# FFN weights converted once to bf16 in DRAM, and streamed from there, in a hybrid decoder block on eight cores

## Chip, cores and metric

One Trainium2 chip, all 8 cores, each with its own 2048 tokens (2 sequences of 8192, four cores each). The metric is device time in microseconds of the slowest core.

## What is computed

A decoder block: RMS norm, one input projection, two mixers side by side (an HGRN2 gated recurrence with 8 heads, and a Mamba-2 SSD with 16 heads), an output projection, then a dense SwiGLU FFN. The FFN is what the change is about:

```
h   = rms_norm(x, pre_ffn_norm_w)                       # 2048 tokens x 2048 a core
hid = silu(h @ w_gate) * (h @ w_up)                     # 2048 x 5632
ff  = hid @ w_down                                      # 2048 x 2048
x   = x + rms_norm(ff, post_ffn_norm_w)
```

All weights arrive as float32; the kernel multiplies in bf16.

## The kernel before

Every core runs the same program on its tokens, in stages that each end in a barrier, at which SP waits for all transfers that were issued:

1. Prefix (0 to about 1920 us): to get the recurrent states at its start, a core reruns the state part of both mixers over three windows of 2048 earlier tokens. In each window `v_task` (v projection into `v_tmp`, weights in `wb[1]`) runs twice, each time with four `h_task` (forget gate projection, weights in `wb[0]`), then the SSD convolutions.
2. Norm and transpose of the core's own tokens; the HGRN stage (about 2080 to 2850), where `s1_task(h)` makes `qt` and `kt` of head h and `s2_task` runs the recurrence; the SSD stage (2850 to 3460), where `conv_chunk` writes `xTp` for each pair of heads j, and `stage_a` and `stage_b` read it.
3. Gates, mixing, output projection (3460 to 4395).
4. FFN (4395 to the end): four groups of 512 tokens. A group loads four x tiles in two rounds through the two buffers `xq0` and `xq1`, normalizes and transposes them into `h2`; does gate and up in 11 blocks of 512 columns; then down in 8 blocks of 256 columns (`db`), into `ff0` to `ff3`; then normalizes `ff`, adds x (loaded again into `xq0` and `xq1`, added on GpSimd) and stores y from the same buffer. The weight buffer `wr` has four slots. Gate and up take one each (pairs 0,1 and 2,3 in turn); a w_down block takes a pair.

All four groups read all three weight matrices. A load that turns float32 in DRAM into bf16 in SBUF is issued from GpSimd ("pool"); plain transfers are issued from SP.

The order of the work on each engine is not the order of the text. `P.op` records units with the tiles they read and write; `flush` gives each a planned cost and puts, on every engine, the unit that is ready first by plan ahead. Each engine then runs its list in order and waits on semaphores. A DMA's planned cost counts 4 bytes an element for a float32 source and 2 for a bf16 one. A unit that reads a tile keeps the next writer of that tile waiting until it is done; for a DMA that means until it has landed. Line 272 is the helper of all matmuls, 276 of transposes, 287 of ScalarE activations, 296, 301 and 305 of VectorE and GpSimd arithmetic, 314 and 315 of copies, 328 of DMAs.

Of the kernel before, what the change touches and what calls it, by code (L numbers as in the profile page):

```python
# [7 lines left out]
BF16 = mybir.dt.bfloat16  # L8
# [4 lines left out]
D = 2048  # L13
# [321 lines left out]
def build(dbg=None, nocc=False, stop=None, psec="abc"):  # L335
# [22 lines left out]
    xg = nc.dram_tensor("xg", [NCORES * 128, XW], F32, addr_space="Local", kind="Internal").ap()  # L358

    w_in_v = w_in.rearrange("(k p) n -> p k n", p=128)  # L360

    with ExitStack() as es:
        P = Prog(nc, es)

        uid = [0]

        def sb(name, shape, dt, stack=None):
            uid[0] += 1
            return (stack or es).enter_context(nc.sbuf_tensor(f"{name}_s{uid[0]}", shape, dt))
# [30 lines left out]
        with ExitStack() as ph:  # L400
# [43 lines left out]
            def v_task(hg):  # L444
                def gen(slot):
                    P.dma("pool", wb[0][:], w_in_v[:, :, 1024 + hg * 512:1024 + (hg + 1) * 512], "wbp0", w=["wbp0"])
                    P.dma("pool", wb[1][:], w_in_v[:, :, 2048 + hg * 512:2048 + (hg + 1) * 512], "wbp1", w=["wbp1"])
                    yield
                    for ti in range(16):
                        bk = 4 + ti % 2  # L450
                        for kc in range(16):
                            P.mm(ps[bk][:, :], hTp[:, kc, ti * 128:(ti + 1) * 128], wb[1][:, kc, :],
                                 start=(kc == 0), stop=(kc == 15), r=["wbp1", f"hTp_{ti // 4}"], w=[f"ps{bk}"])
                        P.cp(v_tm[:, ti, :], ps[bk][:, :], r=[f"ps{bk}"], w=["v_tmp"], eng=("act" if ti % 2 else "dve"))
                        yield
                return gen

            def transposes_bf(s, src, srcname, dst, dstname):
# [218 lines left out]
        with ExitStack() as ph:  # L677
# [41 lines left out]
            for hg in range(2):  # L719
# [10 lines left out]
                def s1_task(h, hh, sq=sq, sf=sf):  # L730
                    p = h % 2
                    qt_, kt_, chs_ = qt[p], kt[p], chs[p]
                    qn, kn, cn = f"qt{p}", f"kt{p}", f"chs{p}"

                    def gen():
                        HL = NT // 2
                        for tg in range(4):
                            bk = proj_fm(sq, hh * 128, tg)
                            P.act(qf[:, tg * 512:(tg + 1) * 512], ps[bk][:, :], AF.Silu, r=[f"ps{bk}"], w=[f"qf_{tg // 2}"])
                        for tg in range(4):  # L740
                            bk = proj_fm(sf, hh * 128, tg)
                            P.act(fg[:, tg * 512:(tg + 1) * 512], ps[bk][:, :], AF.Sigmoid, r=[f"ps{bk}"], w=[f"fg_{tg // 2}"])
                        for hf in range(2):
                            sl = slice(hf * HL, (hf + 1) * HL)
                            fn_, kn_, bn_, gn_ = f"fg_{hf}", f"kk_{hf}", f"bb_{hf}", f"GG_{hf}"
                            P.ts(fg[:, sl], fg[:, sl], lbc[:, 8 + h:9 + h], lbc[:, h:h + 1], ALU.mult, ALU.add, r=[fn_, "lbc"], w=[fn_])
                            P.ts(kk[:, sl], fg[:, sl], -1.0, 1.0, ALU.mult, ALU.add, r=[fn_], w=[kn_])
                            P.act(fg[:, sl], fg[:, sl], AF.Ln, r=[fn_], w=[fn_])
                            P.scan(bb[:, sl], rm[:, sl], fg[:, sl], 0.0, ALU.mult, ALU.add, r=["rm", fn_], w=[bn_])
                            init = 0.0 if hf == 0 else GG[:, HL - 1:HL]  # L750
                            P.scan(GG[:, sl], cst[:, K_ONE:K_ONE + 1].broadcast_to([128, HL]), fg[:, sl], init, ALU.mult, ALU.add,
                                   r=["cst", fn_] + (["GGlast"] if hf else []), w=[gn_] + (["GGlast"] if hf == 0 else []))
                        for hf in range(2):
                            sl = slice(hf * HL, (hf + 1) * HL)
                            gn_ = f"GG_{hf}"
                            P.act(GG[:, sl], GG[:, sl], AF.Exp, r=[gn_] + (["GGlast"] if hf == 0 else []), w=[gn_] + (["GGlast"] if hf == 0 else []))
                            P.stt(qh[:, sl], qf[:, sl], 128.0 ** -0.5, GG[:, sl], ALU.mult, ALU.mult, r=[f"qf_{hf}", gn_], w=[f"qh_{hf}"])
                        P.dma("sp", qhd[h], qh[:], "qhd", r=["qh_0", "qh_1"], w=[f"qhd{h}"])
                        for hf in range(2):
                            sl = slice(hf * HL, (hf + 1) * HL)  # L760
                            cs_ = slice(hf * 16, (hf + 1) * 16)
                            fn_, kn_, bn_, gn_ = f"fg_{hf}", f"kk_{hf}", f"bb_{hf}", f"GG_{hf}"
                            cnh = f"{cn}_{hf}"
                            b3 = bb[:, sl].rearrange("p (c j) -> p c j", j=64)
                            P.act(chs_[:, 0, cs_], b3[:, :, 63], AF.Exp, r=[bn_], w=[cnh])
                            P.act(chs_[:, 2, cs_], b3[:, :, 31], AF.Exp, r=[bn_], w=[cnh])
                            f3 = fg[:, sl].rearrange("p (c j) -> p c j", j=64)
                            P.tt(f3, b3, bc_last(b3[:, :, 31], 64), ALU.subtract, r=[bn_], w=[fn_])
                            P.act(chs_[:, 1, cs_], f3[:, :, 63], AF.Exp, r=[fn_], w=[cnh])
                            P.act(bb[:, sl], fg[:, sl], AF.Exp, r=[fn_], w=[bn_])  # L770
                            P.act(GG[:, sl], fg[:, sl], AF.Exp, r=[fn_], w=[gn_], scale=-1.0)
                            P.stt(qt_[:, sl], qf[:, sl], 128.0 ** -0.5, bb[:, sl], ALU.mult, ALU.mult, r=[f"qf_{hf}", bn_], w=[f"{qn}_{hf}"])
                            P.tt(kt_[:, sl], kk[:, sl], GG[:, sl], ALU.mult, r=[kn_, gn_], w=[f"{kn}_{hf}"])
                        yield
                    return gen()

# [91 lines left out]
        with ExitStack() as ph:  # L868
# [89 lines left out]
            for g in range(2):  # L958
# [18 lines left out]
                for jp in range(4):  # L977
                    j = 4 * g + jp
                    conv_chunk(0, jp * 128, j, xTp[:], "xTp")
                    h0, h1 = 2 * j, 2 * j + 1  # L980
                    jpar = j % 2

# [76 lines left out]
            P.flush()  # L1059

        mixT = sb("mixT", [128, 16, NT], BF16, mid)
        with ExitStack() as ph:
            wb1_ = sb("wb0", [128, 16, 512], BF16, ph)
            wb = [wb1_, wb1_]
# [165 lines left out]
        with ExitStack() as ph:  # L1230
# [9 lines left out]
            junk = sb("junk5", [128, D], BF16, ph)  # L1240
            pjunk = [junk[:, 0:1024], junk[:, 1024:2048]]
            st = sb("st5", [128, 16], F32, ph)
            w_gate_v = w_gate.rearrange("(k p) n -> p k n", p=128)
            w_up_v = w_up.rearrange("(k p) n -> p k n", p=128)
            w_down_v = w_down.rearrange("(f p) n -> p f n", p=128)
            P.dma("sp", pw1[:], pw_d[:, 1, :], "pw1", w=["pw1"])

            def wslot(i):
                return wr[:, i, :].rearrange("p (k n) -> p k n", n=512)

            def dslot(i):
                return wr[:, 2 * i:2 * i + 2, :].rearrange("p a b -> p (a b)")[:, 0:44 * 256].rearrange("p (f n) -> p f n", n=256)

            for tgi in range(NT // TG):
# [33 lines left out]
                                P.act(o_ap, i_ap, AF.Copy, r=[f"ps{bk}", "pp"], w=[h2n], scale=wcol)  # L1288
                for blk in range(11):
                    gsl, usl = (blk % 2) * 2, (blk % 2) * 2 + 1  # L1290
                    P.dma("pool", wslot(gsl), w_gate_v[:, :, blk * 512:(blk + 1) * 512], f"wr{gsl}", w=[f"wr{gsl}"])
                    P.dma("pool", wslot(usl), w_up_v[:, :, blk * 512:(blk + 1) * 512], f"wr{usl}", w=[f"wr{usl}"])
                    for f4 in range(4):
                        fc = blk * 4 + f4
                        k2 = fc % 2
                        ga, ua = ps[k2], ps[2 + k2]
                        for kc in range(16):
                            P.mm(ga[:, :], wslot(gsl)[:, kc, f4 * 128:(f4 + 1) * 128], h2[:, kc, :],
                                 start=(kc == 0), stop=(kc == 15), r=[f"wr{gsl}", h2n], w=[f"ps{k2}"])
                        for kc in range(16):  # L1300
                            P.mm(ua[:, :], wslot(usl)[:, kc, f4 * 128:(f4 + 1) * 128], h2[:, kc, :],
                                 start=(kc == 0), stop=(kc == 15), r=[f"wr{usl}", h2n], w=[f"ps{2 + k2}"])
                        P.act(sg[k2][:], ga[:, :], AF.Silu, r=[f"ps{k2}"], w=[f"sg{k2}"])
                        P.tt(hid[:, fc, :], sg[k2][:], ua[:, :], ALU.mult, r=[f"sg{k2}", f"ps{2 + k2}"], w=["hid"])
                for db in range(8):
                    ds_ = db % 2
                    P.dma("pool", dslot(ds_), w_down_v[:, :, db * 256:(db + 1) * 256], f"wd{ds_}",
                          w=[f"wr{2 * ds_}", f"wr{2 * ds_ + 1}"])
                    for j4 in range(4):
                        bk = 4 + (db * 4 + j4) % 2  # L1310
# [94 lines left out]
```

How the kernel before makes its waits and increments, by code:

```python
        def run(eng, lst, extra=()):  # L227
            for waits, u in lst:
                for s_, v_ in waits:
                    eng.wait_ge(s_, v_)
                ins = None
                for fn in u.fns:
                    ins = fn(eng)
                if u.dma is not None and u.dinc == 1:
                    ins.then_inc(u.ev.sem)
                else:
                    ins.then_inc(u.ev.sem, u.dinc if u.dma is not None else 1)
            for s_, v_ in extra:
                eng.wait_ge(s_, v_)
```

## Time and profile before

| | us |
|---|---|
| median of 2 runs | 7099.67 (6924.33 and 7275.0) |
| the profiled execution | 6809.05 |
| its span on the slowest core (core 5) | 6807.5 |
| spans of all cores | 6764.9 to 6807.5 |
| TensorE matmuls busy | 4869.7 (72%) |
| VectorE, ScalarE, GpSimd busy | 2303.8, 2158.4, 361.9 |
| GpSimd's DMA queue (weights) | 356.66 MB written, 37.9% of 16 engines' span |
| SP's DMA queue | 230.30 MB, 10.8% |

All numbers of the trace are of the profiled execution. A row of a timeline gives start (us), length (us), engine, line, operation, output and inputs, count, and in brackets how long the engine was idle before it and what ended that. A row of windows gives start and end, length, the busy us of TensorE's matmuls, its weight loads, VectorE, ScalarE and GpSimd (with instructions), TensorE's granted clock (1 is 2.4 GHz), the DMA engines' busy share, and GB/s. DMA volumes are bytes written, so a converting load read twice as many.

### The profile page before, as it was taken

How to read it: one execution, taken by the hardware profiler on the slowest of the kernel's cores; microseconds unless marked ns; L12 is line 12 of the kernel's file. 1: busy time of each engine (PE TensorE's matmuls, PEld its weight loads, DVE VectorE, ACT ScalarE, POOL GpSimd, SP SyncE). 2: the span in 40 equal slices, each digit the busy share in tenths (PEclk: the TensorE clock that was granted, in tenths of full speed). 3: DMA queues.
4: the chain of work that ended last, by engine and by line, in shares of the span. 5: the costliest groups of instructions: out<-in, count | busy, mean ns of one | idle time of the engine just before them, and what ended most of it. 6: DMA issues, size and time to landing. Idle time of an engine off the chain costs nothing. (4 is left out here: it accounts for less than half of the span.)

```text
span 6807.5 us, 76576 instructions; the slowest of 8 cores (6764.9 to 6807.5 us)
## 1 busy us (share of the span) xinstructions
PE 4869.7 (72%) x26232; PEld 2616.9 (38%) x26232; DVE 2303.8 (34%) x4698; ACT 2158.4 (32%) x3620; POOL 361.9 (5%) x218
## 2 busy tenths in 40 slices
PE   5885888589736676555446555789749877975987
PEld 3443444344322333322222222334634463463446
DVE  1346235523731646677756541211010011101001
ACT  5631552364142646444544541210020002002000
POOL 0000000000000000000000001200010010001001
PEclk9997999799857778667668777899879988987998
DMA  5132222121024200212232435599879897987988
GB/s 126 25 47 41 79 33 50 55 70 26 13 81 74 44 19 18 54 41 50 54 63 54 87 81 134 154 157 141 110 143 152 113 149 134 149 113 147 145 121 131
DMA packets 514620, 591.84 MB, mean 87 GB/s; under 512 B 14880, under 2 KB 465568, under 8 KB 495392
## 3 DMA queue, kind: packets, MB, share of 16 engines
q0 software_dynamic: 444928, 356.66, 37.9%
q1 hardware_dynamic: 69312, 230.30, 10.8%
q8 instruction: 217, 3.56, 0.2%
q14 instruction: 163, 1.34, 0.1%
HBM read 888.77 MB, written 54.79 MB: 139 GB/s over the span
## 5 line engine op out<-in xcount | busy, mean ns | idle before, releaser
L272 PE MATMUL ps<-h_s,wr_s 128*128 128x512 bf16 x5632 | 1225.2, 381 | 17.4 <-ACT h_s L287 17.4
L272 PE MATMUL ps<-hTp_s,wbp_s 128*128 128x512 bf16 x3456 | 791.0, 389 | 75.4 <-DVE ubp_s L315 30.5
L272 PE MATMUL ps<-hT_s,wb_s 128*128 128x512 bf16 x2816 | 700.5, 410 | 197.9 <-DVE ub_s L315 90.2
L272 PEld LDWEIGHTS ps<-h_s,wr_s 128*128 128x128 bf16 x5632 | 552.8, 98 | 688.7 <-issue 30.2
L272 PE MATMUL ps<-wr_s,hid_s 128*128 128x256 bf16 x5632 | 659.0, 283 | 170.2 <-DMA wr_s<-w_down 170.2
L272 PEld LDWEIGHTS ps<-wr_s,hid_s 128*128 128x128 bf16 x5632 | 569.9, 101 | 260.2 <-issue 176.3
L272 PEld LDWEIGHTS ps<-hTp_s,wbp_s 128*128 128x128 bf16 x3456 | 342.3, 100 | 491.9 <-issue 119.6
L272 PEld LDWEIGHTS ps<-hT_s,wb_s 128*128 128x128 bf16 x2816 | 287.4, 104 | 602.3 <-issue 339.4
L287 ACT ACT_TABLE_LOAD x287 | 368.2, 1283 | 412.5 <-PE ps L272 186.7
L296 DVE TENSOR_TENSOR hid_s<-sg_s,ps 128x512 bf16<-128x512 f32 x176 | 120.9, 687 | 1110.9 <-PE ps L272 1110.9
L287 ACT ACTIVATE sg_s<-ps 128x512 f32<-128x512 f32 x176 | 105.1, 597 | 1080.3 <-PE ps L272 1080.3
L272 PE MATMUL ps<-wbp_s,hTp_s 128*128 128x512 bf16 x1536 | 358.9, 394 | 64.1 <-ACT hTp_s L287 22.8
L276 PE MATMUL ps<-cst_s,T_s 128*128 128x128 f32 (+1 forms) x1200 | 196.4, 310 | 151.0 <-ACT T_s L287 77.1
L272 PE MATMUL ps<-hT_s,mixT_s 128*128 128x512 bf16 x1024 | 223.4, 382 | 79.9 <-DMA hT_s<-w_out 79.9
L315 DVE COPY ff_s<-ps 128x256 f32<-128x256 f32 x64 | 27.1, 423 | 745.2 <-PE ps L272 745.2
L272 PEld LDWEIGHTS ps<-wbp_s,hTp_s 128*128 128x128 bf16 x1536 | 153.5, 101 | 259.3 <-issue 95.4
L276 PE MATMUL ps<-cst_s,xq_s 128*128 128x128 f32 x256 | 49.5, 370 | 280.7 <-ACT xq_s L287 275.2
L314 ACT ACTIVATE ff_s<-ps 128x256 f32<-128x256 f32 x64 | 24.4, 382 | 710.9 <-PE ps L272 710.9
L287 ACT ACTIVATE T_s<-T_s 128x2048 f32<-128x2048 f32 (+1 forms) x75 | 143.0, 1907 | 296.2 <-DVE T_s L305 246.9
L276 PEld LDWEIGHTS ps<-cst_s,T_s 128*128 128x128 f32 (+1 forms) x1200 | 154.6, 162 | 192.6 <-issue 185.3
L301 DVE TENSOR_SCALAR xwt_s<-ps,wst_s 128x64 bf16<-128x64 f32 x768 | 186.0, 280 | 75.6 <-PE ps L276 46.7
L305 DVE SCALAR_TENSOR_TENSOR T_s<-ubp_s,pp_s,T_s 128x2048 f32<-128x2048 f32 x90 | 210.3, 2341 | 0.1
(229 smaller groups left out, 5473.4 us busy)
## 6 DMA issues: line engine op xcount, KB each, us to landing
wr_s<-w_gate POOLq DMA_DIRECT2D x44, 2048.0 KB, 16.6
wr_s<-w_up POOLq DMA_DIRECT2D x44, 2048.0 KB, 25.5
wr_s<-w_down POOLq DMA_DIRECT2D x32, 2816.0 KB, 23.4
T_s<-xpre SPq DMA_DIRECT2D x48, 1024.0 KB, 9.4
wbp_s<-w_in POOLq DMA_DIRECT2D x21, 2048.0 KB, 15.7
xq_s<-x1d SPq DMA_DIRECT2D x32, 1024.0 KB, 8.8
wb_s<-w_in POOLq DMA_DIRECT2D x13, 2048.0 KB, 18.3
xt_s<-xin SPq DMA_DIRECT2D x17, 1024.0 KB, 8.1
```

Of the source, the lines that this page charges most:

```text
L272: return self.op("pe", lambda e: e.matmul(out, lhsT, rhs, start=start, stop=stop), r, w, stop if inc is None else inc, cost=c)
L276: return self.op("pe", lambda e: e.transpose(out, in_, ident), r, w, inc, cost=110.0)
L287: return self.op(eng, lambda e: e.activation(out, in_, func, **kw), r, w, cost=c)
L296: return self.op(eng, lambda e: e.tensor_tensor(out, in0, in1, op), r, w, cost=self._dc(out, 2, eng))
L301: return self.op(eng, lambda e: e.tensor_scalar(out, in0, s1, None, op0), r, w, cost=c)
L305: return self.op("dve", lambda e: e.scalar_tensor_tensor(out, in0, scalar, in1, op0, op1), r, w, cost=self._dc(out, 2))
L314: return self.op("act", lambda e: e.activation(out, in_, AF.Copy), r, w, cost=220.0 + 0.85 * self._n(out))
L315: return self.op(eng, lambda e: e.tensor_copy(out, in_), r, w, cost=self._dc(out, 1, eng))
```

## The change

Three DRAM tensors in bf16, `wg16`, `wu16` and `wd16`, are filled during the mixer by twelve DMAs from DRAM to DRAM that convert on the way, four for each matrix, issued from GpSimd: one after each of the six `v_task` of the prefix, one after heads 0, 3 and 6 of the HGRN stage, and one after the convolution of head pairs 0, 3 and 6 of the SSD stage. Each conversion is entered as a reader of a tile written just before (`v_tmp`, `kt`, `xTp`), so it starts after that. In the FFN all weight blocks are read from the bf16 tensors, without conversion, and issued from SP in place of GpSimd.

```diff
+    wg16 = nc.dram_tensor("wg16", [D, DFF], BF16, kind="Internal").ap()
+    wu16 = nc.dram_tensor("wu16", [D, DFF], BF16, kind="Internal").ap()
+    wd16 = nc.dram_tensor("wd16", [DFF, D], BF16, kind="Internal").ap()
+    cvt = []
+    for src, dst in ((w_gate, wg16), (w_up, wu16)):
+        sv = src.rearrange("r (a b) -> (r a) b", b=1408)
+        dv = dst.rearrange("r (a b) -> (r a) b", b=1408)
+        for i in range(4):
+            cvt.append((sv[i * 2048:(i + 1) * 2048, :], dv[i * 2048:(i + 1) * 2048, :]))
+    for i in range(4):
+        cvt.append((w_down[i * 1408:(i + 1) * 1408, :], wd16[i * 1408:(i + 1) * 1408, :]))
+    cvt_i = [0]
...
+        def cvt_next(after):
+            if cvt_i[0] < len(cvt):
+                s_, d_ = cvt[cvt_i[0]]
+                P.dma("pool", d_, s_, "cvt", r=[after], w=[f"w16_{cvt_i[0]}"])
+                cvt_i[0] += 1
...
+                    cvt_next("v_tmp")
...
+                        if h in (0, 3, 6):
+                            cvt_next(f"{kn}_1")
...
+                    if j in (0, 3, 6):
+                        cvt_next("xTp")
...
+        while cvt_i[0] < len(cvt):
+            cvt_next("CT")
...
-            w_gate_v = w_gate.rearrange("(k p) n -> p k n", p=128)
-            w_up_v = w_up.rearrange("(k p) n -> p k n", p=128)
-            w_down_v = w_down.rearrange("(f p) n -> p f n", p=128)
+            w_gate_v = wg16.rearrange("(k p) n -> p k n", p=128)
+            w_up_v = wu16.rearrange("(k p) n -> p k n", p=128)
+            w_down_v = wd16.rearrange("(f p) n -> p f n", p=128)
...
-                    P.dma("pool", wslot(gsl), w_gate_v[:, :, blk * 512:(blk + 1) * 512], f"wr{gsl}", w=[f"wr{gsl}"])
-                    P.dma("pool", wslot(usl), w_up_v[:, :, blk * 512:(blk + 1) * 512], f"wr{usl}", w=[f"wr{usl}"])
+                    P.dma("sp", wslot(gsl), w_gate_v[:, :, blk * 512:(blk + 1) * 512], f"wr{gsl}", w=[f"wr{gsl}"])
+                    P.dma("sp", wslot(usl), w_up_v[:, :, blk * 512:(blk + 1) * 512], f"wr{usl}", w=[f"wr{usl}"])
...
-                    P.dma("pool", dslot(ds_), w_down_v[:, :, db * 256:(db + 1) * 256], f"wd{ds_}",
+                    P.dma("sp", dslot(ds_), w_down_v[:, :, db * 256:(db + 1) * 256], f"wd{ds_}",
```

## Rows read from the trace of the kernel before

**Rows 1.** Windows by stage: prefix, SSD, then FFN gate/up, down, gap.

```profile
0.00:1920.00 1920.00, 1453.08 (x7632) 753.00 (x7632) 812.09 (x1422) 792.45 (x817) 27.32 (x28) 0.88 0.24 50
...
2850.00:3460.00 610.00, 337.87 (x1813) 166.80 (x1810) 446.04 (x1397) 283.38 (x894) 2.01 (x2) 0.67 0.21 50
...
4457.00:4764.00 307.00, 305.89 (x1408) 138.11 (x1408) 30.25 (x44) 27.56 (x45) 22.96 (x20) 0.99 0.97 145
4764.00:4958.00 194.00, 152.32 (x1281) 130.84 (x1282) 6.14 (x15) 5.38 (x14) 16.48 (x9) 0.88 0.91 113
4958.00:5068.00 110.00, 26.40 (x193) 23.45 (x190) 26.18 (x46) 36.74 (x63) 20.27 (x6) 0.63 0.75 166
```

**Rows 2.** Waits of TensorE, 4395 to the end: us in total, times, longest.

```profile
PE ps L276 <- ACT xq_s L287: 275.2, 8, 61.1
PE ps L272 <- DMA wr_s<-w_down: 170.2, 20, 22.5
```

**Rows 3.** Timeline of the first down stage, TensorE.

```profile
4785.41 40.07 PE L272 MATMUL ps<-wr_s,hid_s 128*128 128x256 bf16 x352 [22.46 <-DMA wr_s<-w_down]
4830.67 22.09 PE L272 MATMUL ps<-wr_s,hid_s 128*128 128x256 bf16 x176 [5.19 <-DMA wr_s<-w_down]
4855.50 40.46 PE L272 MATMUL ps<-wr_s,hid_s 128*128 128x256 bf16 x352 [2.74 <-DMA wr_s<-w_down]
4901.96 41.50 PE L272 MATMUL ps<-wr_s,hid_s 128*128 128x256 bf16 x352 [6.00 <-DMA wr_s<-w_down]
4949.75 22.28 PE L272 MATMUL ps<-wr_s,hid_s 128*128 128x256 bf16 x176 [6.29 <-DMA wr_s<-w_down]
```

**Rows 4.** Timeline of the gap between the first and second group.

```profile
4970.33 9.13 SPq L328 DMA_DIRECT2D y<-xq_s  x2
...
4976.99 1.18 POOL L328 DMA_DIRECT2D wr_s<-w_gate  x1
...
4996.16 4.49 POOL L296 TENSOR_TENSOR xq_s<-xq_s,ff_s 128x2048 f32<-128x2048 f32 x1 [16.84 <-DMA xq_s<-x1d]
...
5010.30 54.80 SPq L328 DMA_DIRECT2D xq_s<-x1d  x6
...
5021.88 1.06 ACT L287 ACTIVATE junk_s<-xq_s 128x1024 bf16<-128x1024 f32 x1 [40.92 <-DMA xq_s<-x1d]
...
5068.44 11.73 PE L272 MATMUL ps<-h_s,wr_s 128*128 128x512 bf16 x46 [4.27 <-ACT h_s L287]
```

**Rows 5.** DMA from 4764 to 4940: queue (packets, MB, share); issues (us to landing).

```profile
q0 software_dynamic: 37601, 19.20, 88.4%
...
wr_s<-w_down POOLq DMA_DIRECT2D x7, 2816.0 KB, 24.4
```

**Rows 6.** DMA from 4088 to 4180, the loads of w_out.

```profile
q0 software_dynamic: 8256, 8.39, 58.6%
...
hT_s<-w_out POOLq DMA_DIRECT2D x3, 2048.0 KB, 14.7
```

**Rows 7.** DMA from 2300 to 2800, SP's queue, mostly stores of 1024 byte rows.

```profile
q1 hardware_dynamic: 8784, 10.36, 5.8%
```

**Rows 8.** Timeline of the prefix: weight block loads around the first v stage's end.

```profile
209.76 1.14 POOL L328 DMA_DIRECT2D wbp_s<-w_in  x1 [194.41 <-PE ps L272]
...
216.38 0.58 ACT L314 ACTIVATE v_tmp_s<-ps 128x512 bf16<-128x512 f32 x1
...
248.50 1.14 POOL L328 DMA_DIRECT2D wbp_s<-w_in  x1 [37.60 <-PE ps L276]
...
267.52 16.49 PE L272 MATMUL ps<-hTp_s,wbp_s 128*128 128x512 bf16 x64 [1.22 <-DMA wbp_s<-w_in]
```

**Rows 9.** Timeline of the SSD stage: last xTp of pair 6, next write.

```profile
3353.86 1.91 ACT L287 ACTIVATE xTp_s<-xTp_s 128x2048 f32<-128x2048 f32 x1
...
3401.49 1.34 DVE L302 TENSOR_SCALAR xTp_s<-ub_s,pp_s 128x2048 f32<-128x2048 f32 x1
```

**Rows 10.** The tile xq, its 1 MB loads and stores, over the span.

```profile
DMA to landing us min/median/max: 3.9/8.6/16.5
```

## The prediction

> **What bounds the kernel now.** I read the stages first, as busy time by window [rows 1]. The reader is to see two kinds of stretch. In the mixer the DMA engines are mostly free (share 0.24 in the first 1920 us, 0.21 in the SSD stage). In the FFN they are full: 0.97 during gate and up, 0.91 during down. But full is not the same as binding. In the gate and up window TensorE is busy 305.9 of 307 us, so there the transfers, however busy, cost nothing. The wait table of TensorE over the FFN [rows 2] says what they do cost: 170.2 us in 20 waits, all of them for w_down. The larger wait, 275.2 us on ScalarE's scaled x tiles, is the gap between two token groups, and needs its own reading.
>
> The order of time in one down stage shows the 20 waits as five a group [rows 3]. The first w_down block goes into slots that the last gate and up block has just left, so TensorE idles 22.46 us for it. Later blocks are issued when the block before last is done; each needs some 24.4 us [rows 5] where TensorE's work on one block is 20.03 us (352 matmuls in 40.07 us), so TensorE waits 5.19, 2.74, 6.00 and 6.29 us more. Sum 42.7 us a group. After each short wait TensorE also starts at a lower clock: 22.09 and 22.28 us for 176 matmuls instead of 20.03, and 40.46 and 41.50 us for 352 instead of 40.07; together 6.1 us a group.
>
> The gap between groups [rows 4] runs from the last down matmul (4972.0) to 5068.44, 96.4 us: store y, load x again into the same tile, add, store, load, normalize, transpose. A megabyte tile landed in 3.9 us at best in this profile [rows 10], but here x issued at 4979.5 reached the add at 4996.16, and x issued at 5010.30 was first read at 5021.88, because the next group's 8 MB of f32 gate and up blocks (the second pair issued at 4976.99) is on the same engines.
>
> **Part 1: w_down read as bf16.** A block is 128 x 44 rows, 352 a DMA engine. Cast rows cost 0.884 x 16 x 176 us / 37601 = 66 ns each at 1024 bytes read [rows 5], and 0.586 x 16 x 92 us / 8256 = 104 ns at 2048 bytes read [rows 6]: 28 ns plus 0.037 ns a byte. Plain rows on SP's queue, 1180 bytes on average, took 0.058 x 16 x 500 us / 8784 = 53 ns [rows 7], which with the same 28 ns is 0.021 ns a byte. A plain 512 byte row is shown nowhere. Bounds: 23 ns (53 ns scaled by bytes, no fixed part) and 66 ns (no gain). I take 28 + 0.021 x 512 = 39 ns, since the queue and the row type are those of rows 7; then a block lands in 352 x 39 ns + 2 us = 16 us (10 to 24). The 2 us are for issue and landing: 24.4 us less 352 x 66 ns leaves 1.1, and 14.7 us [rows 6] less 128 x 104 ns leaves 1.3. That is under 20.03 us, so the four short waits and their slow restarts go. The first one stays, because the slot is still freed last: what is late next is that same block, at 16 us instead of 22.5. Gain 42.7 + 6.1 - 16 = 33 us a group, 131 us for four (bounds 0 and 155).
>
> **Part 2: gate and up as bf16.** Nothing is gained inside the window: TensorE works through. Two blocks at 53 ns x 256 rows are 14 us against 27.8 us of TensorE a block, so the cover stays.
>
> **Part 3: the gap between groups.** SP now issues weight blocks between the y stores and x loads, in the order of the planner. The planner puts y of the first tile ahead of the second pair of blocks, as the trace has it too (4970.33, last matmul 4972.0), so SP does not hold it back. That pair then needs 14 us of the queue, from 4972.5 to about 4987; the x load issued at about 4975 lands behind it at 4990 to 4991 instead of 4996, and everything after meets free engines: y store 6 us instead of 9.6 (5000.7 to 5010.3), x load 5 instead of 11.6. Sum 5 + 3.6 + 6.6 = 15, say 14 us, at three gaps: 42 us (bounds 60 gained, 30 lost). GpSimd loses its 120 issues, which nobody waited for.
>
> The trace has weights and x on two queues, and both still progressed [rows 4]. The Trainium skill, DMA: Bandwidth & Descriptors, section Queues, rings and completion order, says an engine drains one ring in order and takes turns only between rings; that speaks against putting both on SP, since x and y no longer get turns. By that rule x and y at the gap wait for up to two block pairs.
>
> **Part 4: twelve conversions.** Each reads 11.53 MB and writes 5.77 MB. At the cast fit a gate or up conversion is 128 rows of 5632 bytes an engine, 128 x 239 ns = 31 us, w_down much the same: the lower bound, 33 with its fixed part. No DRAM to DRAM copy is in the trace. Cast loads of w_out, alone on the engines, took 14.7 us [rows 6], so 4.19 MB in 12.7 us, 330 GB/s of DRAM traffic while all cores do the same; 17.3 MB at that rate is 52 us. I take 52 us, because the write goes to DRAM as well. The upper end is open; I take 75 us, half as much again.
>
> The Trainium skill, HBM Reference, section Specifications, gives about 358 GB/s a core with both cores of a pair streaming; an estimate from that page is 48 us a conversion, and the 330 GB/s above agree with it.
>
> Where do they lie? Six in the prefix, each queued after a v stage. v ends at 216.38 [rows 8]; the conversion is issued by GpSimd at about 217.5, behind the block issued at 209.76 that occupies the queue until 225, and so runs until 275. The next block on this queue is issued at 248.50, and TensorE starts on it at 267.52 after waiting: it has no cover. It would land at 275 + 14 = 289. That is 21 us on TensorE, in a stretch that is TensorE's; I count 18, as VectorE's and ScalarE's work catches up. It comes once in each of three windows: 54 us (8 at 33 us a conversion, 140 at 75). The other prefix conversion of a window stands behind the block of the B convolution, and the next block is loaded only when four convolutions are through: nothing.
>
> Three in the HGRN stage meet no weight block; small stores get slower: 5 us (0 to 20). Three in the SSD stage hold xTp: the conversion counts as its reader, so the next conv must wait for it. The shortest room is from 3355.8 (SiLU's end) to 3401.49 [rows 9], 45.7 us; pairs 0 and 3 have 51.7 and 49.7 in the same view. With 2 us to issue and 52 to land the excess is 8, 4 and 3 us: 15 us (0 to 93), and VectorE, the busiest there (446 of 610 us, rows 1), has it on its path. The wait on v_tmp adds nothing: the conversion ends at 275, soon after TensorE resumes at 267.52, and that head's matmuls come before the next write of v_tmp. SP waits at each stage's end for all transfers; the last conversion has ended by then. Sum 74 us.
>
> **The sum** is -131 - 42 + 74 = -99 us on the profiled execution's 6809.05 us, ratio 0.985. The two runs shown (6924.33 and 7275.0) lie above it; taking the same 99 us off their median gives 7000 us. A measurement tells this kernel from no change at about 2%, 136 us.
>
> **The rivals.** (a) The conversions are hidden: they run at the 33 us of the cast fit. Then part 4 is 8 + 0 + 2 = 10 us, and the sum -163 us, 6937 us. For it: DMA share 0.24. Against: the write into DRAM. (b) Slower than before: a DRAM to DRAM cast of length T is a new wait in two places, three times each, at the first block load after v in the prefix and at xTp. It costs about 2.5 (T - 29) + 3 (T - 46) + 5 us. Against 173 us of gain it becomes 136 us slower at T = 94 us, and breaks even near 69; at 100 us the sum is +172 us, 7272 us. Against it: every cast in the trace is faster. (c) A plain 512 byte row costs what the cast one did: no gain in part 1, sum +32 us, 7132 us. Rows 7 speak against it. (d) One queue: x and y wait at each gap for weights in front of them. Two pairs of 14 us, less what the free engines give back, is a loss of 10 us a gap instead of a gain of 14; sum -27 us, 7073 us. Against it: the first pair is issued some 20 us before y. This is the result of the page's ring rule named above. (e) The bf16 copies are not read, or the conversions pile up at the end of the mixer: the counts (6 + 3 + 3 = 12) leave none over, so I give it nothing of its own.
>
> **How the numbers follow.** Forecast 0.43, (a) 0.32, (b) 0.11, (c) 0.07, (d) 0.07. Faster by over 2%: (a) and the fast edge of the forecast (0.04), 0.36. Slower by over 2%: (b), 0.11. Within: 0.53. The terms' bounds give about 170 us faster to 80 us slower for 8 in 10, which is 6930 to 7180 on the median. The two runs are 351 us apart and the profiled one 291 us below their median, so a median of the changed kernel may also come out near 6730; the range is 6730 to 7180.
>
> **What would show it.** Right: TensorE's waits for w_down fall from 20 to 4, near 16 us each; down window about 182 us instead of 209; gap about 82; in the prefix a wait of some 21 us for the weight block after the first v stage of each window; SSD convs waiting a few us for a conversion. Wrong: conversions that take over 70 us or under 40, w_down waits that remain at every block, or a gap that is not shorter.

## The result: 1.85% slower, the FFN's gain kept and more than that lost in the mixer

The changed kernel runs 1.0185 times as long as the one before (95% interval 1.0166 to 1.0205; the executions compared are 6925.7 to 6953.35 us for the changed kernel and 6798.45 to 6811.98 us for the one before). The medians over all executions (7153.15 and 6811.73 us) hold some that ran longer at a lower clock on one die or both, more of them on the changed side, so they are not compared, and it is luck that 7153.15 lies in the forecast's range of 6730 to 7180. The forecast was a ratio of 0.985.

The profiled execution took 6953.35 us; its slowest core (core 1) has a span of 6951.8 us. Readings are of the slowest core unless another is named. The eight cores reach the FFN at different times: from 4361.9 to 4395.0 us before, from 4582.5 to 4707.6 us in the changed kernel, so the slowest shows one of the largest losses. Its stages, in the columns of [rows 1]; the last three lines are gate and up, down, and the gap to the next group:

```profile
0.00:2084.00 2084.00, 1463.97 (x7628) 755.26 (x7629) 811.88 (x1421) 791.55 (x815) 30.91 (x34) 0.85 0.36 63
2244.00:3077.00 833.00, 494.97 (x2680) 241.77 (x2680) 371.55 (x907) 372.44 (x818) 10.58 (x24) 0.72 0.30 52
3077.00:3767.00 690.00, 347.96 (x1856) 170.72 (x1856) 449.16 (x1400) 284.08 (x896) 6.90 (x11) 0.66 0.39 72
...
4773.00:5079.00 306.00, 305.32 (x1408) 138.02 (x1408) 29.58 (x43) 28.07 (x46) 0.00 (x0) 0.99 0.43 137
5079.00:5253.00 174.00, 156.74 (x1409) 139.03 (x1408) 17.74 (x26) 15.60 (x33) 8.61 (x2) 0.95 0.56 152
5253.00:5335.00 82.00, 12.94 (x65) 11.85 (x66) 15.42 (x36) 26.85 (x45) 9.38 (x3) 0.56 0.51 171
```

In the FFN the engines' DMA share has fallen from 0.97 to 0.43 and the stretch between the last down matmul of a group (5247.98) and the first gate matmul of the next (5334.94) from 96.4 to 87.0 us. The prefix (to about 2085 us, 1920 before), HGRN (833 us, 753 before) and SSD (690 us, 627 before) stages have each become longer, with the same number of matmuls and nearly the same busy times: they wait.

TensorE's waits in the FFN, against [rows 2], and its down stage, against [rows 3]:

```profile
PE ps L276 <- ACT xq_s L287: 264.3, 8, 53.2
PE ps L272 <- DMA wr_s<-wd: 48.5, 4, 12.2
```

```profile
5091.24 156.74 PE L272 MATMUL ps<-wr_s,hid_s 128*128 128x256 bf16 x1408 [12.23 <-DMA wr_s<-wd]
```

The reader is to see one wait a group where there were five, and after it 1408 matmuls without a break. The price of a row, as in [rows 5], from 5079 to 5235:

```profile
q1 hardware_dynamic: 41128, 21.82, 52.9%
...
wr_s<-wd SPq DMA_DIRECT2D x7, 2816.0 KB, 12.2
```

That is 0.529 x 16 x 156 / 41128 = 32 ns a row of 512 bytes, mostly; the block lands in 12.2 us.

Where the mixer waits is in four rows of the wait table over the whole span (us in total, times, longest):

```profile
PE ps L272 <- DMA wbp_s<-w_in: 126.8, 10, 24.4
...
ACT ost_s L314 <- DMA olocd<-ost_s: 98.9, 14, 43.3
ACT dsbp_s L287 <- DMA dsbp_s<-gl: 90.2, 3, 31.5
...
ACT ebt_s L287 <- DMA abc_s<-acsd: 72.8, 4, 25.6
```

and the same four of the kernel before, in the order of its table:

```profile
PE ps L272 <- DMA wbp_s<-w_in: 48.6, 6, 19.8
...
ACT ost_s L314 <- DMA olocd<-ost_s: 17.4, 13, 4.3
...
ACT dsbp_s L287 <- DMA dsbp_s<-gl: 5.6, 3, 3.2
...
ACT ebt_s L287 <- DMA abc_s<-acsd: 3.8, 1, 3.8
```

The excess is 78 us for weight blocks of the prefix, 85 for dsbp (16 numbers that go out to DRAM and come back broadcast, once a window; the wait covers both trips), 81 for the HGRN output store, and 69 for abc, the SSD stage's broadcast rows. Sum 313 us; the FFN starts 4707.56 - 4394.95 = 313 us later. Waits of different engines need not add up to a stage's length. Here they do, stage by stage: 163 of the 165 us up to the HGRN stage, 81 of its 81 us, 69 of the 67 us from SSD to mixing (table below). The FFN itself is 2412 - 2244 = 168 us shorter. 313 - 168 = 145, and the spans differ by 144 us.

Three of the four waits are for transfers of SP's queue, small ones, which no text of the program ties to a conversion. One conversion in the HGRN stage shows how (issued at 2575.22; DMA from 2577 to 2620, then ScalarE's timeline):

```profile
q0 software_dynamic: 164, 5.37, 94.6%
q1 hardware_dynamic: 144, 0.13, 1.1%
```

```profile
2620.14 0.39 ACT L314 ACTIVATE ost_s<-ps 128x256 f32<-128x256 f32 x1 [43.32 <-DMA olocd<-ost_s]
```

The conversion runs in long pieces, not in 2048 rows: 5.37 MB in 164 packets are 32.7 KB written a piece, so 64 KB read, and the 5.77 MB of a conversion are 176 of them, eleven an engine. (Source and target are contiguous.) A piece holds an engine for 0.946 x 16 x 43 / 164 = 4.0 us. The store of 128 KB, eight rows an engine, landed in 1.8 us before; beside the conversion it landed at about 2620, 3 us before the conversion did (2575.22 + 47.6), and ScalarE, which needs its single staging tile back, stood for 43 us.

The other wait is the one of [rows 8], on GpSimd's own queue:

```profile
221.55 0.57 POOL L328 DMA_DIRECT2D wg<-w_gate  x1 [6.66 <-ACT v_tmp_s L314]
...
255.49 1.18 POOL L328 DMA_DIRECT2D wbp_s<-w_in  x1 [33.37 <-PE ps L276]
...
296.83 16.23 PE L272 MATMUL ps<-hTp_s,wbp_s 128*128 128x512 bf16 x64 [24.38 <-DMA wbp_s<-w_in]
```

### The profile page after: what moved, and what is told of

It is laid out like the page before. It is cut to its first block and busy times, and to the rows that moved or that the text cites. A ratio compares the mean times of both kernels' runs of the same rounds, so it can differ in the third digit from the quotient of the medians.

```text
span 6951.8 us, 76609 instructions; the slowest of 8 cores (6825.9 to 6951.8 us)
## 1 busy us (share of the span) xinstructions
PE 4844.3 (70%) x26232; PEld 2604.9 (37%) x26232; DVE 2305.6 (33%) x4698; ACT 2158.5 (31%) x3620; POOL 201.9 (3%) x110
## 5 line engine op out<-in xcount | busy, mean ns | idle before, releaser
L272 PE MATMUL ps<-hTp_s,wbp_s 128*128 128x512 bf16 x3456 | 805.6, 394 | 232.6 <-DMA wbp_s<-w_in 105.9
L272 PE MATMUL ps<-wr_s,hid_s 128*128 128x256 bf16 x5632 | 623.5, 275 | 48.5 <-DMA wr_s<-wd 48.5
L272 PEld LDWEIGHTS ps<-wr_s,hid_s 128*128 128x128 bf16 x5632 | 554.6, 99 | 118.3 <-issue 50.3
## 6 DMA issues: line engine op xcount, KB each, us to landing
wr_s<-wd SPq DMA_DIRECT2D x32, 2816.0 KB, 12.2
```

What stands on the lines that cost most here:

```text
L272: return self.op("pe", lambda e: e.matmul(out, lhsT, rhs, start=start, stop=stop), r, w, stop if inc is None else inc, cost=c)
```

## The experiments

Main theory: the conversions cost through two things, their place in GpSimd's queue ahead of weight blocks, and the turns that their long pieces take on the engines while small transfers of SP wait. (A turn is what an engine does for one queue before it changes to the other.) Rivals: the volume counts wherever it stands and whatever its pieces; the new FFN queue on SP has a part in it; the FFN's gain is smaller than it looks. Stage times below are from the profiled execution: from the start to the HGRN stage's first instruction, HGRN, SSD with gates and mixing (to the first load of w_out), output projection, FFN. Each row is one execution on its slowest core; for e6, e9 and e10 no second execution backs it.

| us | to HGRN | HGRN | SSD, mixing | output proj. | FFN | span |
|---|---|---|---|---|---|---|
| before | 2078.6 | 753.3 | 1254.6 | 308.5 | 2412.5 | 6807.5 |
| changed | 2243.6 | 833.9 | 1321.7 | 308.3 | 2244.2 | 6951.8 |
| e3, mixer half | 2227.4 | 831.6 | 1291.9 | 308.1 | 2385.6 | 7044.6 |
| e4, GpSimd queue | 2221.9 | 818.9 | 1292.0 | 307.8 | 2241.7 | 6882.3 |
| e1, 5.6 KB rows | 2201.1 | 784.6 | 1271.1 | 306.7 | 2241.6 | 6805.0 |
| e9, 22.5 KB rows | 2217.3 | 805.0 | 1286.7 | 308.5 | 2237.3 | 6854.9 |
| e5, 1.4 KB rows | 2208.0 | 773.9 | 1292.7 | 310.3 | 2241.2 | 6826.1 |
| e6, prefix moved | 2070.3 | 825.6 | 1285.5 | 307.4 | 2243.7 | 6732.5 |
| e10, halved | 2085.7 | 832.8 | 1323.7 | 400.1 | 2241.8 | 6883.9 |
| e7, all moved | 2092.4 | 763.1 | 1233.9 | 346.0 | 2244.2 | 6679.7 |
| e8, moved and small | 2066.9 | 754.2 | 1249.6 | 328.3 | 2243.6 | 6642.6 |

**e3, the mixer half alone.**

```diff
-            w_gate_v = wg16.rearrange("(k p) n -> p k n", p=128)
+            w_gate_v = w_gate.rearrange("(k p) n -> p k n", p=128)
...
-                    P.dma("sp", wslot(gsl), ...
+                    P.dma("pool", wslot(gsl), ...
```

(the same for up and down.)

> The mixer half alone: all twelve conversions as in the change, but the FFN reads the float32 matrices from GpSimd as before. Separate halves: 6812 + 313 - 20 = about 7100 us. If the slower mixer came with the new FFN in some way: near 6812.

Measured: ratio 1.0405 (1.0351 to 1.046), 7046 us at best. The FFN takes 2386 us, near the 2412 of before, and has its waits for f32 blocks:

```profile
PE ps L272 <- DMA wr_s<-w_down: 159.4, 20, 24.2
...
PE ps L272 <- DMA wbp_s<-w_in: 126.9, 10, 24.2
```

The mixer is slow without the new FFN. It starts the FFN at 4659, not 4708: the same mixer code gave 4641 (e4), 4659 and 4708 in three profiled executions, so its loss is 246 to 313 us. Some 20 us of that band are the chip's: the kernel before has 6778.42 us at best where e1 to e4 ran, and 6798.45 in the result. The rest goes roughly with the conversions' own length. The three small waits (ost, dsbp, abc) are 224, 247 and 262 us in that order; the second conversion of the HGRN stage took 42.4, 48.8 and 47.6 us, those of the SSD stage 42 to 44, 44 and 47. What sets that length is not shown. A difference between two runs' mixers that is smaller than this band proves nothing by itself.

**e2, the FFN half alone.** It converts only the first block of each matrix, in three small conversions ahead of the gate stage, and all blocks read that one; the FFN multiplies by the wrong weights from the second block on.

```diff
+    cvt.append((w_gate[:, 0:512], wg16[:, 0:512]))
+    cvt.append((w_up[:, 0:512], wu16[:, 0:512]))
+    cvt.append((w_down[:, 0:256], wd16[:, 0:256]))
...
-                    P.dma("sp", wslot(gsl), w_gate_v[:, :, blk * 512:(blk + 1) * 512], ...
+                    P.dma("sp", wslot(gsl), w_gate_v[:, :, 0:512], ...
```

> The FFN half alone: it streams bf16 blocks from SP, but all gate, up and down blocks are the same first block of each matrix, converted once in three small transfers in the output stage; the other columns are never converted, so the FFN multiplies by the wrong weights. If the gain of the FFN (2412 to 2243 us) and the loss of the mixer are separate, the time is 6812 - 170 = about 6640 us. If the mixer's loss has another cause than the conversions, it stays over 6800.

Measured: 6694.55 us at best, where the kernel before has 6778.42 on the same chip. That is 84 us less, not 170. Core 1 of the profiled execution, with a span of 6687.4 us, shows both halves of that: its FFN runs from 4442.76 to 6687.4, 2244.6 us, the full gain; but TensorE waited 138.6 us for `wb`, where the same core had 56.3 before, because the first weight block of the gates, issued at 3431.33, stood on GpSimd's queue behind the three conversions, the last of which took 87.6 us to land:

```profile
PE ps L272 <- DMA wb_s<-w_in: 138.6, 3, 78.0
...
PE ps L272 <- DMA wr_s<-wd: 48.6, 4, 12.4
```

So the FFN's gain is real and separate, and the experiment's own conversions, small as they are, repeated the fault under study.

**e4, bf16 blocks from GpSimd.** The edit is `"pool"` for `"sp"` in the three DMAs of the FFN.

> As the change, but the FFN's bf16 blocks are issued from GpSimd, on a queue of their own beside SP's x and y. If the FFN's gain is the format (half the bytes read), 6938 us within 15. If x and y on SP stand behind the weights (my rival d), this kernel is faster by 10 to 24 us a gap, 30 to 70 us in all; if SP's way of issuing is what made the blocks fast, w_down waits come back and it is slower by up to 130 us.

Measured: 6864.49 us at best, 61 us less than the changed kernel's best (20 of them are the chip's, see e3). But the stage table puts that difference in the mixer (4641 against 4708), whose code is the same; the FFN is 2241.7 against 2244.2 us. w_down waits are 65.9 us in place of 48.5. The FFN's gain is the format; which queue issues it makes no difference that the FFN shows. The total alone would have misled here.

**e1, e9, e5: the size of the pieces, same places.** A slice of columns is not contiguous, and the trace shows it row by row: e1's second HGRN conversion is 1957 packets for 5.51 MB (2532 to 2570), 2.8 KB written each.

```diff
     for src, dst in ((w_gate, wg16), (w_up, wu16)):
-        sv = src.rearrange("r (a b) -> (r a) b", b=1408)
-        dv = dst.rearrange("r (a b) -> (r a) b", b=1408)
         for i in range(4):
-            cvt.append((sv[i * 2048:(i + 1) * 2048, :], dv[i * 2048:(i + 1) * 2048, :]))
+            cvt.append((src[:, i * 1408:(i + 1) * 1408], dst[:, i * 1408:(i + 1) * 1408]))
```

e1 does this (down: 2816 rows of 1024 elements). e5 takes every fourth group of 352 elements (down: 256). e9 keeps whole rows of 5632 elements and pads the bf16 rows by 32.

> Same conversions, same bytes, same places; only their shape changes, from 176 contiguous pieces of 64 KB read (11 an engine) to rows of 5.6 or 4 KB. Theory P (the engines take turns between the two queues piece by piece, so that a small transfer of eight rows an engine waits for eight 64 KB pieces at 4.0 us): SP's small transfers no longer wait. The store of ost waits 20 us in sum in place of 98.9, abc under 10 in place of 72.8, the copy of dsbp under 15 in place of 90.2; the waits for weight blocks behind a conversion on GpSimd's own queue stay (some 60 us more than before the change). 6938 - 235 = about 6700 us. Theory V (what counts is the conversions' volume): as the changed kernel, 6938 us, within 30.

Measured: ratio 1.004 (1.0021 to 1.006), 6806.55 us at best: more than the 6700 of theory P, far less than the 6938 of theory V. The waits:

```profile
ACT ost_s L314 <- DMA olocd<-ost_s: 57.6, 18, 10.9
...
ACT dsbp_s L287 <- DMA dsbp_s<-gl: 48.3, 3, 17.4
...
ACT ebt_s L287 <- DMA abc_s<-acsd: 23.5, 6, 8.3
```

From 262 us (224 in e4) to 129 us for the three, with the waits for weight blocks unchanged at 127.8. Pieces matter, but half of the small transfers' waits stays.

> Places as in the change; the bf16 tensors have padded rows, so that a conversion of gate or up is rows of 22.5 KB read (32 an engine) and one of down rows of 8 KB (88 an engine). If a turn is one piece, the ost store that falls into the up conversion waits for eight pieces of some 1.4 us and lands after about 13 us (43 with 64 KB pieces). If a turn is as many bytes whatever the pieces, it waits as with 5.6 KB rows, 10.9 us, or as with 64 KB, 43 us. Sum of ost waits 60 to 75 us, span about 6850.

> Places as in the change, but each conversion is cut into rows of 1.4 KB read (0.7 KB written) for gate and up, 1 KB read for down: 512 to 704 rows an engine. Sizes so far: with 64 KB pieces the longest wait of ost was 43 us, with 5.6 KB rows 10.9 us. Theory P (a small transfer waits turn by turn for pieces of the other queue, and a turn is as long as its pieces): the longest ost wait falls further, under 6 us, the sum of the waits for ost, dsbp and abc from 129 us (5.6 KB rows) to under 60, and the time to about 6740 to 6770 us (0.990 to 0.997 of before). Rival (a turn is a fixed share of bytes or time once rows are small): as with 5.6 KB rows, ratio 1.004. The waits for weight blocks on GpSimd's own queue (127.8 us) stay in both.

Measured, e9 then e5:

```profile
ACT ost_s L314 <- DMA olocd<-ost_s: 73.4, 17, 23.0
ACT dsbp_s L287 <- DMA dsbp_s<-gl: 69.8, 3, 25.8
```

```profile
ACT dsbp_s L287 <- DMA dsbp_s<-gl: 50.2, 3, 17.9
...
ACT ost_s L314 <- DMA olocd<-ost_s: 39.7, 17, 5.8
DVE xTp_s L302 <- DMA wd<-w_down: 39.5, 3, 20.0
...
ACT ebt_s L287 <- DMA abc_s<-acsd: 25.6, 7, 6.7
```

e9's span is 6854.9 us, as expected. How long a turn is can be read from the landing of the HGRN output store better than from a wait, which starts only when ScalarE wants the tile back. The store that took longest beside a w_up conversion, with pieces of 64, 22.5, 5.6 and 1.4 KB (the changed kernel, e9, e1, e5; DMA issues within 1 us from 2576, 2551, 2535 and 2543):

```profile
olocd<-ost_s SPq DMA_DIRECT2D x1, 128.0 KB, 43.8
```

```profile
olocd<-ost_s SPq DMA_DIRECT2D x1, 128.0 KB, 23.5
```

```profile
olocd<-ost_s SPq DMA_DIRECT2D x1, 128.0 KB, 12.8
```

```profile
olocd<-ost_s SPq DMA_DIRECT2D x1, 128.0 KB, 11.4
```

Beside the w_down conversion of the same stage, with 64, 8, 4 and 1 KB, it is 40.8, 13.9, 13.3 and 11.5 us. The first of each row is cut off by the end of the conversion. The 23.5 us are neither one piece a turn (13 us) nor a turn that ignores the pieces (10.9 or 43). If each of the store's eight rows on an engine waits for one turn, a turn with 22.5 KB is 23.5/8 = 2.9 us, two pieces of 47.7/32 = 1.5 us; with 5.6 KB it is 1.6 us, about five pieces of 42.6/128 = 0.33 us; and from 8 KB down it hardly gets shorter. (The 10.9 us that the expectations put down to 5.6 KB rows was a wait beside w_down, in rows of 4 KB; beside w_up e1 has 6.8 us at most. e9's loss of 223 us in the mixer lies only just under e4's 246 with long pieces, so for e9 the landing is the evidence and not the span.)

e5 came out with ratio 1.006 (0.9992 to 1.0129), not under 1. Its longest ost wait, 5.8 us, is as theory P had it, but the landings of 11.4 and 11.5 us are not shorter by more than a tenth or so, and the three sums are 115.5 us in all, not 60. In the SSD stage smaller rows make the conversions longer, 62 to 69 us for three of the w_down ones against 47 with long pieces, so more small transfers meet one, and VectorE, which can't write xTp again before the conversion has landed, waits 39.5 us for it (17.1 in e1, no such row in the changed kernel). The HGRN stage is 11 us shorter than in e1 and the part from SSD to mixing 22 us longer. So between the rows of e1 and of e5 nothing more was won: the rival was right on the turns, and the longer conversions cost what little the store gained.

**e6 and e10: the queue's order in the prefix, with long pieces.**

```diff
-                    cvt_next("v_tmp")
...
                         P.act(A[:, tg * 512:(tg + 1) * 512], ps[bk][:, :], AF.Sigmoid, r=[f"ps{bk}"], w=[An])
+                        if h == 4 and tg == 0:
+                            cvt_next("wbp0")
...
+                        if j == 4 and tg == 0:
+                            cvt_next("wbp0")
```

(after the line that goes, the first addition is in `h_task`, the second in `conv_task`.)

> 64 KB pieces as in the change; only the six conversions of the prefix move: one follows the gate weights' block of the second head half, one the second block of the convolutions, so that no weight block stands behind them and no dsbp copy falls into them. Theory: TensorE's waits for wbp go back from 127 to about 50 us, the waits for dsbp from 80 to 90 to about 10, so the prefix is shorter by some 130 of its 165 us; HGRN and SSD stay as slow as in the change. Ratio 1.0185 - 0.019 = about 1.000. Rival (any conversion in the prefix costs the same, wherever it stands, since x tiles and weights share the engines with it): ratio stays near 1.018.

Measured: 6734.06 us at best, against 6774.1 us for the kernel before on the same chip; I had expected no difference. The part up to the HGRN stage is 2070.3 us, 173 less than in the changed kernel and 8 less than before, with six conversions of 64 KB pieces inside it. So their volume by itself costs nothing there. ScalarE's wait for dsbp is 1.5 us in all, and

```profile
PE ps L272 <- DMA wbp_s<-w_in: 45.2, 4, 18.9
```

> Places as in the change, but each of the six prefix conversions is halved (1024 rows of 1408, pieces of 45 KB), and the six other halves run beside the output projection. The weight block behind the conversion: if it waits because it stands in the same queue behind the conversion, the half conversion is through some 24 us earlier, and TensorE's wait for it falls from 24.4 to under 5 us in each window, the sum over wbp from 127 to 55 to 65 us. If it is slow because the engines are shared in general, it falls only by half of the excess, to about 90. The dsbp waits fall from 90 to under 60. Span about 6850.

```diff
+    cvt = ([(a[0:1024, :], b[0:1024, :]) for a, b in cvt[0:6]] + cvt[6:]
+           + [(a[1024:2048, :], b[1024:2048, :]) for a, b in cvt[0:6]])
```

and the six second halves follow the loads of w_out. Measured:

```profile
PE ps L272 <- DMA wbp_s<-w_in: 58.3, 7, 21.7
...
ACT dsbp_s L287 <- DMA dsbp_s<-gl: 10.2, 3, 5.2
```

Half the conversion in the same place costs not half but next to nothing: 2085.7 us to the HGRN stage. In the first window one half landed at 249.1 and the weight block behind it was issued at 249.55; the other landed at 446.0 and dsbp was read back at 446.17. That is a queue with a length, not a share of a load. But the six halves beside the output projection made it 400.1 us instead of 308.5 (TensorE waited 87.6 us on x1t, that is on x loads and x1 stores that came late); with 308.5 us there the span would be some 6792 us.

**e7 and e8: all twelve moved.** Beside e6's places: one after the first v tile of each HGRN v stage (a stage without stores), one after each B convolution, two behind the loads of w_out. e8 also has e5's rows.

```diff
-                    P.cp(v_tm[:, ti, :], ps[bk][:, :], r=[f"ps{bk}"], w=["v_tm"], eng=("act" if ti % 2 else "dve"))
+                    P.cp(v_tm[:, ti, :], ps[bk][:, :], r=[f"ps{bk}"], w=["v_tm"] + (["vgate"] if ti == 0 else []), eng=("act" if ti % 2 else "dve"))
+                    if ti == 0:
+                        cvt_next("vgate")
...
-                        if h in (0, 3, 6):
-                            cvt_next(f"{kn}_1")
...
                 conv_chunk(1, g * 128, 8 + g, BT[:], "BT")
+                cvt_next("BT")
...
-                    if j in (0, 3, 6):
-                        cvt_next("xTp")
...
                       r=[], w=["hT"])
+            while cvt_i[0] < len(cvt):
+                cvt_next("hT")
```

> 64 KB pieces, all twelve moved: the prefix as in the run before this, two at the start of the HGRN v stages (no store of ost in them), two after the B convolution of the SSD stage, two behind the output weights, beside the output projection. Waits for ost back to some 20 us, abc partly left (some 40 us), and one or two x loads of the output projection may come late (up to 40 us). Ratio about 0.985 to 0.990 of before.

> All twelve moved and cut into small rows. If both causes (the queue's order and the long turns) are what the mixer lost, nearly all of the FFN's 170 us is left: ratio 0.975 to 0.980 of before, about 6640 us.

Measured: e7 ratio 0.982 (0.9737 to 0.9903), 6669 to 6681 us; e8 ratio 0.9777 (0.9697 to 0.9858), 6644 to 6649 us. In e8:

```profile
PE ps L272 <- DMA wbp_s<-w_in: 43.0, 5, 20.5
...
ACT ost_s L314 <- DMA olocd<-ost_s: 16.9, 12, 3.8
```

Both waits are back at the level of before, HGRN takes 754.2 us against 753.3, and what is left of the mixer's loss is 20 us in the output projection, where conversions and x tiles still share the engines. The FFN starts at 4399.0, 4 us later than before the change. e7 and e8 differ in the pieces alone: 25 us between the best executions, 37 between the profiled ones, of which the output projection has 18. With the places right, the pieces are the smaller matter; where small transfers can't be avoided, as in e1, they are a third to a half of the mixer's loss (169 us left, of 246 to 313).

## Why the prediction was wrong

The step that failed is part 4, in the sentence "Three in the HGRN stage meet no weight block; small stores get slower: 5 us (0 to 20)", and with it the "nothing" for the second prefix conversion of a window and the SSD stage's 15 us, which counted the wait on xTp only. Measured against it, in the profiled executions:

- The length of a conversion was about right: 45.1 to 47.4 us for down, nearly alone on the engines, where I had 52, and where rival (a) had 33. 17.3 MB in 46 us are 376 GB/s, more than the 330 of w_out that I scaled by. It is no constant: with the same pieces it was 36 to 44 us for down in e4, and 30 to 33 us for the w_up ones in e7. Rival (b) made the length the danger, with break-even near 69 us. It did come out slower, but at 47 us, by another mechanism.
- The weight block behind the conversion: mechanism right, mis-sized. Predicted 21 us a window, 18 counted, 54 in all; measured 78 in the waits, 24.4 the longest. (The working lets 52 us run from 225 to 275; to 277 it gives 23 us.) The catching up by VectorE and ScalarE that I allowed for wasn't seen.
- Small transfers on SP's queue: 5 us in all allowed, 235 us measured (81 ost, 85 dsbp, 69 abc). I had looked for which weight block falls into a conversion and not for which small transfer does, though GpSimd's and SP's lists of the trace had both. dsbp stands in the prefix at 437.50 in the trace of before, and the second conversion of a window, issued at 435.39 in the changed kernel, took 69.9 us to land; I wrote "nothing" for it because no weight block follows.
- I read the conversion as 128 rows of 5632 bytes an engine, as the diff spells it. It was eleven pieces of 64 KB. In the HGRN stage the length doesn't grow with smaller pieces (47.6 us, then 47.7, 42.6 and 46.1 in e9, e1 and e5), in the SSD stage it does (47 us, up to 59, 62 and 69). The turns depend on the pieces: the store landed after 43.8, 23.5, 12.8 and 11.4 us at most.
- The wait on xTp, 15 us, didn't occur in the changed kernel: there is no row for it (with smaller rows it came, 17.1 us in e1 and 39.5 in e5). The conversion took 45 to 47 us where I had 52, and the waits for abc made the room of 45.7 us [rows 9] longer. The upper bound of that term was also added up wrongly: with 75 us a conversion, rooms of 45.7, 49.7 and 51.7 us leave 84 us, not 93.
- Parts 1 to 3, the FFN: -173 us predicted for down stages and gaps, -168 measured, of unlike parts. Down: five waits to one, right; the first block takes 12.2 us and not 16, as a 512 byte row takes 32 ns and not 39; from the last gate and up matmul (5079.0) to the last down matmul (5247.98) it is 169 us where it was 209 in the first group, so 40 gained in place of 33; over all four it is 152 where I had 131. The gaps: 87.0 us in place of 96.4, 84.5 in place of 93.5, 84.5 in place of 86.5, so 20 gained where I had 42. The FFN's start, which I hadn't counted, is 4 us longer. 152 + 20 - 4 = 168. Rival (c) is out, by the 32 ns. Rival (d) is out by e4: with its own queue for the weights the FFN is 2241.7 us, with one queue 2244.2.

What the runs show in the mixer is a wait in one queue's order (e6, e10) and a wait for another queue's turns (e1, e9, e5). These are the two halves of the ring rule of the Trainium skill that I cited against part 3; I applied it to the FFN and not to the mixer. The Trainium skill, DMA: Bandwidth & Descriptors, section Queues, rings and completion order, has the engine change rings only after a whole packet; that the landing of one and the same store grew with the conversion's pieces, 12.8, 23.5 and 43.8 us for 5.6, 22.5 and 64 KB, agrees with it. Why short pieces go several to a turn, about five at 5.6 KB, is not shown.

Not settled: what sets the length of a conversion, and with it why the same mixer code lost 246, 264 and 313 us in three profiled executions.

## What to carry to other kernels

Bulk traffic isn't free just because the DMA engines' share in a stretch is low (0.24 in the prefix before). List, for its whole length, what is issued on its own queue behind it, and every small transfer of other queues that an engine waits for at once, and put it where there is neither. Look in the trace at the pieces that a copy really runs in: here both contiguous shapes, rows of 1408 and of 2048 elements, ran as pieces of 32 KB written (164 packets for 5.37 MB, 157 for 5.14 MB), while slices of columns kept their rows. Short rows have a price too: w_down conversions of 62 to 69 us in place of 47, and a wait of 39.5 us for the tile that they hold. And judge each half of a change by its own stages: here a gain of 168 us and a loss of 313 added up to a small number that told of neither.

## What the runs showed of the hardware that was not expected

- A 128 KB store that lands in 1.8 us took up to 43.8 us beside one converting DRAM to DRAM copy of 64 KB pieces, 23.5 us beside 22.5 KB rows, and 11.4 to 13.9 us beside rows of 8, 5.6, 4, 1.4 and 1 KB.
- The same copy of 64 KB pieces, 11.53 MB read and 5.77 MB written, took 45.1 to 47.6 us in the HGRN and SSD stages of the changed kernel, 36.4 to 44.0 in e4, and four of w_up 30.2 to 33.3 in e7.
- SP is held while it issues: at the FFN's start, with pw, two x tiles and the first weight block issued within 2.7 us, the next three blocks take 8.8 to 10.3 us to issue, where the median is 0.36 us. The x tiles of the second round wait behind them, and the FFN's first gate matmul comes 66 us after the stage's start, not 62 as before. SP's timeline of the changed kernel:

```profile
4708.88 1.32 SPq L328 DMA_DIRECT2D wr_s<-wg  x1
4710.25 10.29 SPq L328 DMA_DIRECT2D wr_s<-wu  x1
4720.59 8.77 SPq L328 DMA_DIRECT2D wr_s<-wg  x1
4729.39 8.75 SPq L328 DMA_DIRECT2D wr_s<-wu  x1
4738.61 5.73 SPq L328 DMA_DIRECT2D xq_s<-x1d  x2
```

- Plain rows of 512 bytes take 32 ns an engine on SP's queue, half of the 66 ns of the converting rows with the same target [rows 5].
